# Gate-up weights of every routed expert freed, loaded and awaited in two halves

## The chip, the cores and the metric

One core of a Trainium2 chip runs the kernel. The metric is the time of one execution on the device, in microseconds (us). Three runs of the kernel before gave a median of 1310.89 us (1310.57 to 1313.78).

## What is computed

A trunk of two residual layers over 256 tokens of width 1024, all in float32. Layer 0 mixes tokens by differential attention, layer 1 by a gated linear recurrence (HGRN2). Behind each mixer stands a mixture of experts, and it is there that the change is made:

```python
def swiglu(x, w_gate_up, w_down):
    gate, up = jnp.split(x @ w_gate_up, 2, axis=-1)
    return (jax.nn.silu(gate) * up) @ w_down

for layer in range(DEPTH):                       # DEPTH = 2
    h = diff_attention(x, ...) if layer % 2 == 0 else hgrn2(x, ...)
    x = layer_norm(ALPHA * x + h, ...)
    idx, w = route(x, w_router[layer], bias[layer])   # 8 of 64 experts for each token
    h = routed_experts(x, idx, w, w_gate_up[layer], w_down[layer]) \
        + swiglu(x, ws_gate_up[layer], ws_down[layer])
    x = layer_norm(ALPHA * x + h, ...)
```

An expert has a gate-up matrix of 1024 x 512 (2048 KB) and a down matrix of 256 x 1024 (1024 KB). All 64 experts of a layer are used, so each layer reads 64 x 3 MB of expert weights from HBM, whatever the routing.

## The kernel before

**Groups and turns.** The experts of a layer are taken in 26 groups (`GROUPS`). Two groups of two experts come first: experts 0 to 3, whose places are fixed, so that their weights can be fetched before the routing is known. Then come 12 turns (`TURNS`) of five experts, in the order of their load. A turn has a wide group of three experts (slots 0, 1, 2, with 64, 32 and 32 columns of tokens) and an odd group of two (slots 3, 4, with 64 columns each). Each slot is one buffer for a gate-up and one for a down matrix: slot 0 lies in `stream`, slots 1 and 2 in `w_gu` and `w_dn`, slots 3 and 4 in `odd`. So a group's weights can be fetched only once TensorE has read those of the same slots one turn earlier.

**A group on TensorE.** `gather` brings the group's tokens together, `gate_up` multiplies them with the gate-up weights (J = 8 steps over the contraction, in each one matmul for a tile of columns), `turn_hidden` transposes the hidden values, `down` multiplies them with the down weights in two halves of the output columns, and `scatter` adds the result into the layer's sum in PSUM. The function `step` interleaves these, and the parts of the next group, in an order written out by hand. A gate-up matrix lies in its buffer with the 8 blocks of 512 columns side by side; step j reads block j alone.

**Who loads.** All transfers are issued by SyncE (SP), in program order, on one queue that 16 DMA engines drain. `load_fixed` fetches the first two groups, `load_first_turn` the first turn, `load_group` the groups of turns 2 to 11 in a loop (`it` from 1 to 10), and `load_last_turn` the twelfth. `load_group` (L425) waits on the semaphore `gu_ps`, which TensorE raises at the end of each `gate_up`, then issues whole gate-up matrices (L432), one DMA each, then waits on `dn_ps` and issues the down matrices (L435).

**Halves where they are already used.** In the first turn slots 3 and 4 are loaded in two halves: the first one on `half_ps`, which TensorE raised in the middle of the second fixed group's `gate_up`. In the last turn `load_gate_halves` issues a gate-up matrix as two DMAs, both after `gu_ps`, and `gate_up` waits for the second half (`tail_gu_in`) in its middle.

```python
for j in range(J):
    if last and j == J // 2:
        for s in slots:
            pe.wait_ge(tail_gu_in[s], 16 * (g // GROUPS + 1))
```

**Between the layers' experts** lie the mixers, the normalisations and the routing, which the change does not touch.

Of the kernel before, what the change touches and what calls it, by code (L numbers as in the profile page):

```python
# [18 lines left out]
J = D // P  # L19
# [9 lines left out]
NE, NG, TOPG, TOPK = 64, 8, 4, 8  # L29
# [7 lines left out]
TURN = 5  # L37
TURNS = (NE - FIXED) // TURN
GROUPS = 2 + 2 * TURNS
# [95 lines left out]
def build_trunk(nc, x_in, attn_w_in, attn_w_out, attn_lambda, attn_subln, hgrn_w_in, hgrn_w_out,  # L135
# [7 lines left out]
    def sem(name):  # L143
        return ctx.enter_context(nc.semaphore(name))

    with ctx:
# [30 lines left out]
        GU, DN = J * 2 * FF, FT * D  # L177

        def gate_up_of(slot):

            if slot == 0:
                return stream[:, 0, :]
            return w_gu[:, slot - 1, :] if slot < 3 else odd[:, (slot - 3) * GU:(slot - 2) * GU]
# [102 lines left out]
        gu_in = [sem(f"gu_in{s}") for s in range(5)]  # L286
        ln2_in = sem("ln2_in")
        first_in = sem("first_in")
        tail_gu_in, tail_dn_in = ([sem(f"tail_{n}_in{s}") for s in range(5)] for n in ("gu", "dn"))
        dn_in = [sem(f"dn_in{s}") for s in range(5)]  # L290
        out_stored = sem("out_stored")
        x_ready, x_split = sem("x_ready"), sem("x_split")
# [56 lines left out]
        def _(sp):  # L349
# [41 lines left out]
            def load_first_turn(layer):  # L391

                g = layer * GROUPS + 2
                sp.wait_ge(order_ok, layer + 1)
                e = [FIXED] + [expert_at(FIXED + i) for i in range(1, TURN)]

                def piece(s, i, n):
                    cols = slice(i * GU // n, (i + 1) * GU // n)
                    sp.dma_start(gate_up_of(s)[:, cols], expert_gu(layer, e[s])[:, cols]).then_inc(gu_in[s], 16)

                for i in range(4):
                    if i < 3:
                        sp.wait_ge(quarter_ps, 3 * layer + i + 1)
                    else:
                        sp.wait_ge(gu_ps, g - 1)
                    for s in (1, 2):
                        piece(s, i, 4)
                for i in range(2):
                    if i < 1:
                        sp.wait_ge(half_ps, layer + 1)  # L410
                    else:
                        sp.wait_ge(gu_ps, g)
                    for s in (3, 4):
                        piece(s, i, 2)
                sp.wait_ge(sh_ps, TT * (layer + 1))
                piece(0, 0, 1)
                sp.dma_start(sh_down, shared_w_down[layer].rearrange("(p j) n -> p (j n)", j=FT)).then_inc(sdn_in, 16)
                sp.wait_ge(dn_ps, 2 * g - 2)
                for s in (1, 2):
                    sp.dma_start(down_of(s), expert_dn(layer, e[s])).then_inc(dn_in[s], 16)  # L420
                sp.wait_ge(dn_ps, 2 * g)
                for s in (3, 4):
                    sp.dma_start(down_of(s), expert_dn(layer, e[s])).then_inc(dn_in[s], 16)

            def load_group(layer, it, u):  # L425

                g = it * 2 + (layer * GROUPS + 2 + u)
                slots = (0, 1, 2) if u == 0 else (3, 4)
                e = {s: expert_at(it * TURN + (FIXED + s)) for s in slots}
                sp.wait_ge(gu_ps, g - 1)  # L430
                for s in slots:
                    sp.dma_start(gate_up_of(s), expert_gu(layer, e[s])).then_inc(gu_in[s], 16)  # L432
                sp.wait_ge(dn_ps, g * 2 - 2)
                for s in slots:
                    sp.dma_start(down_of(s), expert_dn(layer, e[s])).then_inc(dn_in[s], 16)  # L435

            def load_gate_halves(layer, g, slots):

                e = {s: expert_at(NE - TURN + s) for s in slots}
                sp.wait_ge(gu_ps, g - 1)  # L440
                for part_, landed in enumerate((gu_in, tail_gu_in)):
                    cols = slice(part_ * GU // 2, (part_ + 1) * GU // 2)
                    for s in slots:
                        sp.dma_start(gate_up_of(s)[:, cols], expert_gu(layer, e[s])[:, cols]).then_inc(landed[s], 16)
                return e

            def load_last_turn(layer):

                g = layer * GROUPS + GROUPS - 2
                e = load_gate_halves(layer, g, (0, 1, 2))  # L450
                sp.wait_ge(dn_ps, 2 * g - 2)
                for s in (0, 1, 2):
                    sp.dma_start(down_of(s), expert_dn(layer, e[s])).then_inc(dn_in[s], 16)
                g += 1
                e = load_gate_halves(layer, g, (3, 4))
                sp.wait_ge(dn_ps, 2 * g - 2)
                for half, landed in enumerate((dn_in, tail_dn_in)):
                    cols = slice(half * BANK, (half + 1) * BANK)
                    for s in (3, 4):
                        dst, src = (v.rearrange("p (f n) -> p f n", f=FT)[:, :, cols] for v in (down_of(s), expert_dn(layer, e[s])))  # L460
                        sp.dma_start(dst, src).then_inc(landed[s], 16)
# [18 lines left out]
            for layer in range(DEPTH):  # L480
# [40 lines left out]
                s = OV[layer]  # L521
# [19 lines left out]
        def _(pe):  # L541
# [226 lines left out]
                                  start=(tt == 0), stop=(tt == TT - 1))  # L768
                t.then_inc(xg_ps, 1)

            def gate_up(g, u, slots, turns, halves=False, last=False, bank=5):
                pe.wait_ge(xg_ev, 3 * g + (4, 1)[u])
                for s in slots:
                    pe.wait_ge(gu_in[s], turns[s])
                tiles = [(s, a, a + LIGHT) for s, a in zip((slots[0],) + slots, range(0, P, LIGHT))] if len(slots) == 3 else \
                        [(s, a, a + SLOTS) for s, a in zip(slots, range(0, P, SLOTS))]
                for j in range(J):
                    if last and j == J // 2:
                        for s in slots:
                            pe.wait_ge(tail_gu_in[s], 16 * (g // GROUPS + 1))  # L780
                    for s, a, b in tiles:
                        t = pe.matmul(ps[a:b, bank, :], xg[:, u, j, a:b],  # L782
                                      gate_up_of(s)[:, j * BANK:(j + 1) * BANK],
                                      start=(j == 0), stop=(j == J - 1))
                    if halves and j == J // 2 - 1:
                        t.then_inc(half_ps, 1)
                t.then_inc(gu_ps, 1)

# [48 lines left out]
            def experts(layer):  # L837
# [97 lines left out]

                def gates_of(it):

                    return [it * 16 + 16 * (TURNS * layer + 1)] + [it * 16 + 16 * ((TURNS + 4) * layer + 5)] * 2 \
                        + [it * 16 + 16 * ((TURNS + 2) * layer + 3)] * 2

                def downs_of(it):

# [2 lines left out]
                def first_groups():  # L945

                    g = base
                    gates = [None] + [16 * ((TURNS + 4) * layer + 1)] * 2 + [16 * ((TURNS + 2) * layer + 1)] * 2
                    downs = downs_of(-1)
                    gather(g, 0, bank=1)  # L950
                    turn_table()
# [9 lines left out]
                        gate_up_quarter(g, q, gates)  # L961
                    pe.wait_ge(gates_ok, layer + 1)
                    turn_pick(g, 0, ((0, 2), True))
                    gate_up(g + 1, 1, (3, 4), gates, halves=True, bank=7)
                    turn_list()
                    turn_pick(g + 1, 1, ((2, 2), False))
                    pe.wait_ge(shT_ev, TT * layer + 1)
# [16 lines left out]
                    scatter(g + 1, 1, 0)  # L984
                    turn_pick(g + 2, 0, ((FIXED, 3), False))

                def step(it, u, closing=False, last=False):

                    g = it * 2 + (base + 2 + u)
                    slots, gates, downs = ((0, 1, 2), (3, 4))[u], gates_of(it), downs_of(it)  # L990
                    ahead = u == 1 and not last
                    gate_up(g, u, slots, gates, last=closing)
                    if ahead:
                        gather(g + 1, 0)
                    if not last:
                        scatter(g - 1, 1 - u, 1)
                    turn_hidden(g, u)
                    if ahead:
                        gather(g + 1, 1)
                    if u == 0:  # L1000
                        turn_pick(g + 1, 1, ((it * TURN + (FIXED + 3), 2), False))
                    down(g, u, 0, slots, downs)
                    if ahead:
                        gather(g + 1, 2)
                    down(g, u, 1, slots, downs, last)
                    if ahead:
                        gather(g + 1, 3)
                    scatter(g, u, 0, last=last)
                    if ahead:
                        turn_pick(g + 1, 0, ((it * TURN + (FIXED + TURN), 3), False))  # L1010
# [68 lines left out]
                steps(SHARED_AT, RESIDUAL_AT)  # L1079
                residual()  # L1080
                steps(RESIDUAL_AT, TURNS - 1)
                step(TURNS - 1, 0, closing=True)
                scatter(base + GROUPS - 2, 0, 1)
                overflow()
                step(TURNS - 1, 1, closing=True, last=True)
                scatter(base + GROUPS - 1, 1, 1, last=True)


# [10 lines left out]
            n = 14  # L1099
# [928 lines left out]
```

## Time and profile before

| | |
|---|---|
| median of 3 runs | 1310.89 us (1310.57 to 1313.78) |
| the profiled execution, its own time | 1311.98 us |
| its span, first to last instruction | 1309.6 us |
| TensorE matmul busy | 1226.4 us, 94% |
| VectorE / ScalarE busy | 290.2 us / 342.5 us |
| bytes moved by DMA | 455.07 MB, mean 347 GB/s |
| mean granted TensorE clock | 0.983 |

The span is 2.4 us shorter than the execution's own time, because something lies around the first and the last instruction. A busy TensorE is not one at its peak, since matmuls are pipelined and their ends are modelled. The DMA share is the mean busy share of the 16 DMA engines. It can come out at 1.01 or slightly more, since one packet's record can overlap the next.

### The profile page before, as it was taken

What the parts mean: (1) busy time and instruction counts of PE and PEld (TensorE: products, weight loads), DVE (VectorE), ACT (ScalarE), POOL (GpSimd) and SP (SyncE); (2) the same over time, 40 slices, a digit from 0 to 9 for tenths busy, and PEclk for the clock granted to TensorE, in tenths of its full rate; (3) what the DMA queues carried; (4) which work ended last, traced back from release to release, by engine and by line L of the source; (5) the groups of instructions that cost most, each with busy time, mean ns of one, the idle gap of its engine ahead of it and who ended that gap; (6) DMA issues with size and microseconds to landing.
All of it is one profiled execution on the core that took longest, in us unless ns stands there. A gap on an engine that the chain in (4) does not pass through costs nothing.

```text
span 1309.6 us, 19342 instructions
## 1 busy us (share of the span) xinstructions
PE 1226.4 (94%) x7421; PEld 621.6 (47%) x7422; DVE 290.2 (22%) x671; ACT 342.5 (26%) x881; POOL 0.2 (0%) x4
## 2 busy tenths in 40 slices
PE   9998999999999888999999989999999998888996
PEld 5454554444444443444478555544444444344442
DVE  1233541101111111111305923511111111111013
ACT  1233323222222222222114532232222222222221
POOL 0000000000000000000000000000000000000000
PEclk9999999999999998999999999999999999999899
DMA  8363679999999999999853337699999999999995
GB/s 291 129 272 113 239 266 375 425 423 426 425 423 426 428 425 425 424 426 419 331 213 130 129 119 280 248 369 426 428 423 423 425 427 424 425 425 424 426 419 205
DMA packets 64767, 455.07 MB, mean 347 GB/s; under 512 B 5824, under 2 KB 6224, under 8 KB 30672
## 3 DMA queue, kind: packets, MB, share of 16 engines
q1 hardware_dynamic: 64720, 454.41, 84.8%
q8 instruction: 34, 0.56, 0.2%
q14 instruction: 13, 0.11, 0.0%
HBM read 453.34 MB, written 1.05 MB: 347 GB/s over the span
## 4 chain that ended last, share of the span: by engine, by line
PE 66%; DMA 26%; DVE 2%; ACT 2%; issue 1%; SPq 1%; DVEq 0%
PE ps L782 21%; DMA odd<-in_moe_w_gate_up 19%; PE ps L575 9%; PE ps L821 8%; PE ps L753 5%; PE ps L602 4%; PE ps L586 4%; DMA w_dn<-in_moe_w_down 4%; PE ps L832 4%; DMA w_gu<-in_moe_w_gate_up 2%; PE ps L843 2%; PE ps L932 1%; DMA stream<-in_hgrn_w_in 1%; PE ps L797 1%; PE ps L921 1%
## 5 line engine op out<-in xcount | busy, mean ns | idle before, releaser
L1193 ACT ACTIVATE work<-ps 128x256 f32<-128x256 f32 (+3 forms) x252 | 119.8, 477 | 609.2 <-PE ps L782 422.8
L782 PE MATMUL ps<-odd,work 128*64 128x512 f32 x832 | 198.4, 632 | 31.3 <-DMA odd<-in_moe_w_gate_up 30.9
L782 PE MATMUL ps<-stream,work 128*32 128x512 f32 x768 | 171.1, 598 | 12.6 <-DMA w_gu<-in_moe_w_gate_up 8.5
L782 PE MATMUL ps<-w_gu,work 128*32 128x512 f32 x768 | 171.1, 598 | 0.0
L575 PE MATMUL ps<-stream,xT 128*128 128x512 f32 x320 | 142.8, 597 | 0.3 <-ACT xT L1193 0.2
L1858 DVE TENSOR_TENSOR y_lo<-ps,y_hi 128x512 fp32r<-128x512 f32 x104 | 72.0, 692 | 302.2 <-ACT y_hi L1193 302.2
L782 PEld LDWEIGHTS ps<-odd,work 128*64 128x64 f32 x832 | 67.3, 145 | 149.5 <-issue 149.5
L1853 DVE SCALAR_TENSOR_TENSOR work<-work,small,ps 128x256 f32<-128x256 f32 x52 | 25.0, 480 | 477.3 <-ACT work L1193 462.8
L753 PE MATMUL ps<-pick,x_hi 128*128 128x256 f32 x416 | 114.3, 307 | 0.0
L753 PEld LDWEIGHTS ps<-pick,x_hi 128*128 128x128 f32 x416 | 78.9, 190 | 58.9 <-issue 58.9
L753 PE MATMUL ps<-pick,x_lo 128*128 128x256 f32 x416 | 103.5, 282 | 0.0
L782 PEld LDWEIGHTS ps<-stream,work 128*32 128x32 f32 x768 | 50.2, 110 | 112.2 <-issue 111.9
L821 PE MATMUL ps<-odd,work 128*64 128x512 f32 x416 | 100.3, 604 | 0.9 <-ACT work L1193 0.9
L1193 ACT ACTIVATE y_hi<-ps 128x512 fp32r<-128x512 f32 x104 | 62.2, 598 | 130.0 <-PE ps L821 130.0
L821 PE MATMUL ps<-stream,work 128*32 128x512 f32 x384 | 87.0, 593 | 8.4 <-ACT work L1193 6.9
L821 PE MATMUL ps<-w_dn,work 128*32 128x512 f32 (+1 forms) x416 | 94.4, 595 | 0.0
L575 PEld LDWEIGHTS ps<-stream,xT 128*128 128x128 f32 x320 | 58.9, 190 | 69.5 <-issue 67.5
L832 PE MATMUL ps<-y_hi,place 128*128 128x512 f32 x208 | 87.5, 421 | 1.2 <-DVE y_lo L1858 1.2
L832 PE MATMUL ps<-y_lo,place 128*128 128x512 f32 x208 | 82.3, 396 | 0.0
L753 PEld LDWEIGHTS ps<-pick,x_lo 128*128 128x128 f32 x416 | 79.1, 190 | 0.4 <-issue 0.4
L832 PEld LDWEIGHTS ps<-y_hi,place 128*128 128x128 f32 x208 | 39.1, 188 | 49.3 <-issue 38.6
L602 PE MATMUL ps<-stream,odd 128*128 128x512 f32 x128 | 58.0, 608 | 1.2 <-issue 0.8
(224 smaller groups left out, 1063.3 us busy)
## 6 DMA issues: line engine op xcount, KB each, us to landing
w_gu<-in_moe_w_gate_up SPq DMA_DIRECT2D x44, 2048.0 KB, 22.9
odd<-in_moe_w_gate_up SPq DMA_DIRECT2D x44, 2048.0 KB, 24.4
w_dn<-in_moe_w_down SPq DMA_DIRECT2D x52, 1024.0 KB, 25.5
odd<-in_moe_w_down SPq DMA_DIRECT2D x48, 1024.0 KB, 22.2
stream<-in_moe_w_gate_up SPq DMA_DIRECT2D x22, 2048.0 KB, 16.6
stream<-in_moe_w_down SPq DMA_DIRECT2D x24, 1024.0 KB, 23.9
odd<-in_moe_w_gate_up SPq DMA_DIRECT2D x16, 1024.0 KB, 17.1
stream<-in_hgrn_w_in SPq DMA_DIRECT2D x8, 2048.0 KB, 8.1
```

The lines of the kernel that those rows point to most:

```text
L575: t = pe.matmul(ps[:, unit_bank(n), :], xT[:, j, tt * P:(tt + 1) * P], w[:, j, :], start=(j == 0), stop=(j == J - 1))
L586: t = pe.matmul(ps[:, n % 4, i * SEQ:(i + 1) * SEQ], w[:, j, c:c + P], xT[:, j, :], start=(j == 0), stop=(j == J - 1))
L602: t = pe.matmul(ps[:, tt * HALVES + c, :], oT[:, h, tt * P:(tt + 1) * P], w[:, h, :], start=(h == 0), stop=(h == HEADS - 1))
L753: t = pe.matmul(ps[:, bank, i * 2 * P:(i + 1) * 2 * P].rearrange("p (u c) -> p u c", u=2), half[:, tt, j, :], pick[:, :, tt, :], start=(n ...
L782: t = pe.matmul(ps[a:b, bank, :], xg[:, u, j, a:b], gate_up_of(s)[:, j * BANK:(j + 1) * BANK], start=(j == 0), stop=(j == J - 1))
L797: t = pe.matmul(ps[a:a + SLOTS, 5, :], xg[:, 0, j, a:a + SLOTS], gate_up_of(s)[:, j * BANK:(j + 1) * BANK], start=(j == 0), stop=(j == J - 1))
L821: t = pe.matmul(ps[a:b, 5 + 2 * half, :], hidT[:, u, f, a:b], down_of(s)[:, at:at + BANK], start=(f == 0), stop=(f == FT - 1))
L832: t = pe.matmul(ps[:, tt * HALVES + half, :], place[:, u, tt * P:(tt + 1) * P], y[:, half, :], start=first and y is y_hi, stop=last and y ...
L843: t = pe.matmul(ps[:, SHARED_BANK[tt], :], xT[:, j, tt * P:(tt + 1) * P], w[:, j * BANK:(j + 1) * BANK], start=(j == 0), stop=(j == J - 1))
L1193: return nc.scalar.activation(out_, in_, func, **kw)
L1853: stt(out=hid[:, u, :], in0=silu[:, u, :], scalar=gate_slot[:, u:u + 1], in1=ps[:, bank, FF:2 * FF], op0=ALU.mult, op1=ALU.mult).then_inc( ...
L1858: tt_op(y_lo[:, half, :], ps[:, 5 + 2 * half, :], y_hi[:, half, :].bitcast(F32), ALU.subtract).then_inc(ylo_ok, 1)
```

## The change

Every routed group's gate-up weights go in halves. TensorE raises `half_ps` in the middle of every `gate_up` (not only of one). SP waits on it, issues the first halves of the slots (blocks 0 to 3 of each expert, 1024 KB), then waits on `gu_ps` and issues the second halves. `gate_up` waits for the first halves at its start and for the second ones (`gu_rest_in`) in its middle. Slot 0 of the first turn is issued as two halves one behind the other. The fixed experts, the shared expert, all down weights and the arithmetic stay as they are.

```diff
@@ load_first_turn
                 def piece(s, i, n):
                     cols = slice(i * GU // n, (i + 1) * GU // n)
-                    sp.dma_start(gate_up_of(s)[:, cols], expert_gu(layer, e[s])[:, cols]).then_inc(gu_in[s], 16)
+                    sp.dma_start(gate_up_of(s)[:, cols], expert_gu(layer, e[s])[:, cols])\
+                      .then_inc(gu_in[s] if i < n // 2 else gu_rest_in[s], 16)
...
-                piece(0, 0, 1)
+                for i in range(2):
+                    piece(0, i, 2)
...
+            def gate_halves(layer, g, before, slots, e):
+
+                for i, landed in enumerate((gu_in, gu_rest_in)):
+                    cols = slice(i * GU // 2, (i + 1) * GU // 2)
+                    if i == 0:
+                        sp.wait_ge(half_ps, before)
+                    else:
+                        sp.wait_ge(gu_ps, g - 1)
+                    for s in slots:
+                        sp.dma_start(gate_up_of(s)[:, cols], expert_gu(layer, e[s])[:, cols]).then_inc(landed[s], 16)
+
             def load_group(layer, it, u):
...
-                sp.wait_ge(gu_ps, g - 1)
-                for s in slots:
-                    sp.dma_start(gate_up_of(s), expert_gu(layer, e[s])).then_inc(gu_in[s], 16)
+                gate_halves(layer, g, it * 2 + (layer * (GROUPS - 1) + u), slots, e)
...
@@ load_last_turn
-                e = load_gate_halves(layer, g, (0, 1, 2))
+                e = {s: expert_at(NE - TURN + s) for s in range(TURN)}
+                gate_halves(layer, g, layer * (GROUPS - 1) + GROUPS - 4, (0, 1, 2), e)
...
@@ gate_up
                 for j in range(J):
-                    if last and j == J // 2:
+                    if rest and j == J // 2:
                         for s in slots:
-                            pe.wait_ge(tail_gu_in[s], 16 * (g // GROUPS + 1))
+                            pe.wait_ge(gu_rest_in[s], rest[s])
...
-                    if halves and j == J // 2 - 1:
+                    if j == J // 2 - 1:
                         t.then_inc(half_ps, 1)
```

SP's queue, in the loop of `load_group`, the odd group (slots 3 and 4). Before, one wait and two whole matrices (4096 columns a partition):

```order
L432 ISA [waits gu_ps]
L432 DMA odd<-in_moe_w_gate_up 128x4096
L432 ISA
L432 DMA odd<-in_moe_w_gate_up 128x4096
L433 ISA
L435 ISA [waits dn_ps]
L435 DMA odd<-in_moe_w_down 128x2048
```

The same place after the change:

```order
L436 ISA [waits half_ps]
L436 DMA odd<-in_moe_w_gate_up 128x2048
L436 ISA
L436 DMA odd<-in_moe_w_gate_up 128x2048
L436 ISA [waits gu_ps]
L436 DMA odd<-in_moe_w_gate_up 128x2048
L436 ISA
L436 DMA odd<-in_moe_w_gate_up 128x2048
L444 ISA
L446 ISA [waits dn_ps]
L446 DMA odd<-in_moe_w_down 128x2048
```

The order of the bytes on the queue has stayed: first halves, second halves, down weights, then the next group. The first two transfers have moved ahead, to the middle of the `gate_up` that frees them, and a matrix is two DMAs of 2048 columns a partition.

TensorE, the same group's `gate_up` in the loop of `step`. Before:

```order
L782 MATMUL ps<-odd,work 64x512 [waits gu_in4,gu_in3]
L782 MATMUL ps<-odd,work 64x512 x15
L747 REGISTER_ALU
L749 ISA [waits pick_ok]
L753 MATMUL ps<-pick,x_hi 128x256 [waits xg_ev]
```

After:

```order
L784 MATMUL ps<-odd,work 64x512 [waits gu_in4,gu_in3,xg_ev]
L784 MATMUL ps<-odd,work 64x512 x7
L784 MATMUL ps<-odd,work 64x512 [waits gu_rest_in4,gu_rest_in3]
L784 MATMUL ps<-odd,work 64x512 x7
L749 REGISTER_ALU
```

The 16 matmuls are the same; a wait for the second halves has come between the first eight and the last eight, and nothing else has moved.

## Rows read from the trace of the kernel before

**Rows 1.** The page's slices: 40 equal parts of the span.
```profile
PE   9998999999999888999999989999999998888996
...
DMA  8363679999999999999853337699999999999995
GB/s 291 129 272 113 239 266 375 425 423 426 425 423 426 428 425 425 424 426 419 331 213 130 129 119 280 248 369 426 428 423 423 425 427 424 425 425 424 426 419 205
```
**Rows 2.** Windows over turns 2 to 12 of each layer: engines, clock, DMA share, GB/s.
```profile
224.00:618.00 394.00, 368.44 (x2276) 173.73 (x2268) 49.10 (x99) 95.20 (x265) 0.00 (x0) 0.98 1.01 424
883.00:1277.00 394.00, 368.65 (x2276) 174.01 (x2268) 49.11 (x99) 95.08 (x264) 0.00 (x0) 0.98 1.01 424
```
**Rows 3.** Chain that ended last, layer 0, three turns: start us, us, what.
```profile
379.28 26.39 DMA odd<-in_moe_w_gate_up
...
405.81 8.80 PE ps L782 x32
...
415.30 27.38 DMA odd<-in_moe_w_gate_up
...
442.81 8.80 PE ps L782 x32
...
452.30 27.36 DMA odd<-in_moe_w_gate_up
```
**Rows 4.** DMA in one turn, 405.7 to 442.7 us.
```profile
DMA packets 1441, 15.74 MB, mean 425 GB/s; under 512 B 160, under 2 KB 160, under 8 KB 160
```
**Rows 5.** DMA where only 8 KB packets ran: 1252 to 1278, 596 to 617, 1255 to 1276 us.
```profile
DMA packets 1500, 10.90 MB, mean 419 GB/s; under 512 B 169, under 2 KB 169, under 8 KB 169
...
DMA packets 1205, 8.80 MB, mean 419 GB/s; under 512 B 132, under 2 KB 132, under 8 KB 132
...
DMA packets 1203, 8.78 MB, mean 418 GB/s; under 512 B 131, under 2 KB 131, under 8 KB 131
```
**Rows 6.** Windows around the start of turn 2, both layers, then five single microseconds.
```profile
216.00:228.00 12.00, 11.67 (x97) 4.57 (x90) 1.17 (x2) 2.81 (x9) 0.00 (x0) 1.00 0.76 294
875.00:887.00 12.00, 11.69 (x97) 4.54 (x90) 1.17 (x2) 2.83 (x9) 0.00 (x0) 1.00 0.77 294
...
218.00:219.00 1.00, 1.00 (x16) 0.31 (x12) 0.00 (x0) 0.00 (x0) 0.00 (x0) 1.00 1.02 426
219.00:220.00 1.00, 1.00 (x12) 0.27 (x8) 0.00 (x0) 0.00 (x0) 0.00 (x0) 1.00 0.55 213
220.00:221.00 1.00, 1.00 (x16) 0.27 (x8) 0.00 (x0) 0.00 (x0) 0.00 (x0) 1.00 0.18 74
221.00:222.00 1.00, 1.00 (x10) 0.49 (x3) 0.00 (x0) 0.39 (x1) 0.00 (x0) 1.00 0.06 25
222.00:223.00 1.00, 0.99 (x6) 0.53 (x4) 0.48 (x1) 0.00 (x0) 0.00 (x0) 1.00 1.03 197
```
**Rows 7.** SP's issues around the start of turn 2 of layer 0.
```profile
212.25 0.85 SPq L423 DMA_DIRECT2D odd<-in_moe_w_down  x2
221.73 0.34 SPq L432 DMA_DIRECT2D stream<-in_moe_w_gate_up  x1
222.25 0.85 SPq L432 DMA_DIRECT2D w_gu<-in_moe_w_gate_up  x2
227.65 0.33 SPq L435 DMA_DIRECT2D stream<-in_moe_w_down  x1
```
**Rows 8.** Chain: the first turn's wide gate-up, layer 0 and layer 1.
```profile
214.51 7.01 PE ps L782 x64
...
873.50 7.00 PE ps L782 x64
```
**Rows 9.** The page's DMA issues, KB each, us to landing.
```profile
w_gu<-in_moe_w_gate_up SPq DMA_DIRECT2D x44, 2048.0 KB, 22.9
odd<-in_moe_w_gate_up SPq DMA_DIRECT2D x44, 2048.0 KB, 24.4
...
stream<-in_moe_w_gate_up SPq DMA_DIRECT2D x22, 2048.0 KB, 16.6
```
**Rows 10.** Waits of SP's own queue: us in total, times, longest.
```profile
SPq L432 <- PE ps L782: 312.4, 40, 14.2
```
**Rows 11.** Timeline, TensorE's first matmuls behind a DMA: [idle before <-releaser].
```profile
405.81 8.78 PE L782 MATMUL ps<-odd,work 128*64 128x512 f32 x32 [2.08 <-DMA odd<-in_moe_w_gate_up]
...
479.79 7.09 PE L782 MATMUL ps<-odd,work 128*64 128x512 f32 x32 [3.00 <-DMA odd<-in_moe_w_gate_up]
...
590.73 7.09 PE L782 MATMUL ps<-odd,work 128*64 128x512 f32 x32 [1.49 <-DMA odd<-in_moe_w_gate_up]
...
618.17 0.62 PE L821 MATMUL ps<-stream,work 128*32 128x512 f32 x2 [0.73 <-DMA w_dn<-in_moe_w_down]
```
**Rows 12.** Window where TensorE's granted clock fell.
```profile
406.00:408.00 2.00, 2.00 (x6) 0.60 (x5) 0.00 (x0) 0.00 (x0) 0.00 (x0) 0.53 1.01 418
```
**Rows 13.** Chain at the end of each layer's experts.
```profile
589.32 28.71 DMA w_dn<-in_moe_w_down
...
624.75 7.10 PE ps L782 x32
...
1251.16 25.97 DMA w_dn<-in_moe_w_down
```

More of the change, by code:

```diff
@@ L288, in build_trunk @@
         first_in = sem("first_in")
-        tail_gu_in, tail_dn_in = ([sem(f"tail_{n}_in{s}") for s in range(5)] for n in ("gu", "dn"))
+        gu_rest_in, tail_dn_in = [sem(f"gu_rest_in{s}") for s in range(5)], [sem(f"tail_dn_in{s}") for s in range(5)]
         dn_in = [sem(f"dn_in{s}") for s in range(5)]
@@ L409, in load_first_turn @@
                     if i < 1:
-                        sp.wait_ge(half_ps, layer + 1)
+                        sp.wait_ge(half_ps, layer * (GROUPS - 1) + 1)
                     else:
@@ L435, in load_group @@
                     sp.dma_start(down_of(s), expert_dn(layer, e[s])).then_inc(dn_in[s], 16)
[L437 to L445, printed above, removed]
             def load_last_turn(layer):
                 g = layer * GROUPS + GROUPS - 2
-                e = load_gate_halves(layer, g, (0, 1, 2))
+                e = {s: expert_at(NE - TURN + s) for s in range(TURN)}
+                gate_halves(layer, g, layer * (GROUPS - 1) + GROUPS - 4, (0, 1, 2), e)
                 sp.wait_ge(dn_ps, 2 * g - 2)
@@ L454, in load_last_turn @@
                 g += 1
-                e = load_gate_halves(layer, g, (3, 4))
+                gate_halves(layer, g, layer * (GROUPS - 1) + GROUPS - 3, (3, 4), e)
                 sp.wait_ge(dn_ps, 2 * g - 2)
@@ L769, in turn_pick, with gate_up @@
                 t.then_inc(xg_ps, 1)
-            def gate_up(g, u, slots, turns, halves=False, last=False, bank=5):
+            def gate_up(g, u, slots, turns, rest=None, bank=5):
                 pe.wait_ge(xg_ev, 3 * g + (4, 1)[u])
@@ L936, in gates_of, with rests_of @@
                 def gates_of(it):
-                    return [it * 16 + 16 * (TURNS * layer + 1)] + [it * 16 + 16 * ((TURNS + 4) * layer + 5)] * 2 \
-                        + [it * 16 + 16 * ((TURNS + 2) * layer + 3)] * 2
+                    return [it * 16 + 16 * (TURNS * layer + 1)] + [it * 16 + 16 * ((TURNS + 2) * layer + 3)] * 2 \
+                        + [it * 16 + 16 * ((TURNS + 1) * layer + 2)] * 2
+                def rests_of(it):
+                    return [it * 16 + 16 * (TURNS * layer + 1)] + [it * 16 + 16 * ((TURNS + 1) * layer + 2)] * 2 \
+                        + [it * 16 + 16 * (TURNS * layer + 1)] * 2
                 def downs_of(it):
@@ L947, in first_groups @@
                     g = base
-                    gates = [None] + [16 * ((TURNS + 4) * layer + 1)] * 2 + [16 * ((TURNS + 2) * layer + 1)] * 2
+                    gates = [None] + [16 * ((TURNS + 2) * layer + 1)] * 2 + [16 * ((TURNS + 1) * layer + 1)] * 2
                     downs = downs_of(-1)
@@ L963, in first_groups @@
                     turn_pick(g, 0, ((0, 2), True))
-                    gate_up(g + 1, 1, (3, 4), gates, halves=True, bank=7)
+                    gate_up(g + 1, 1, (3, 4), gates, bank=7)
                     turn_list()
@@ L985, in first_groups, with step @@
                     turn_pick(g + 2, 0, ((FIXED, 3), False))
-                def step(it, u, closing=False, last=False):
+                def step(it, u, last=False):
                     g = it * 2 + (base + 2 + u)
@@ L991, in step @@
                     ahead = u == 1 and not last
-                    gate_up(g, u, slots, gates, last=closing)
+                    gate_up(g, u, slots, gates, rests_of(it))
                     if ahead:
@@ L1081, in experts @@
                 steps(RESIDUAL_AT, TURNS - 1)
-                step(TURNS - 1, 0, closing=True)
+                step(TURNS - 1, 0)
                 scatter(base + GROUPS - 2, 0, 1)
                 overflow()
-                step(TURNS - 1, 1, closing=True, last=True)
+                step(TURNS - 1, 1, last=True)
                 scatter(base + GROUPS - 1, 1, 1, last=True)
```

## The prediction

> **What bounds the kernel now.** Look at the slices first [rows 1]: TensorE is at 8 or 9 tenths nearly everywhere, which tells nothing, since matmuls are pipelined. The GB/s line tells more. It stands at 423 to 428 in two long blocks, the two layers' experts. The windows over turns 2 to 12 confirm it [rows 2]: for 394 us in each layer the 16 DMA engines are busy at 1.01 and move 424 GB/s, while TensorE has 25 us without a matmul. Then the chain of waits [rows 3]: a DMA of 26 to 27 us, the odd group's gate-up, the next DMA. It reads like a loop "gate-up frees the buffer, the load follows, gate-up waits", which an earlier issue would shorten. The packet count says otherwise [rows 4]: in one turn (405.7 to 442.7) the engines move 15.74 MB, just that turn's five experts, without a pause. The 27 us are time in the queue, not in flight. What bounds turns 6 to 12 is how fast the engines drain packets; earlier turns run ahead on TensorE's pace, but the engines are full there too, so every microsecond in which they idle or work slower before the last turn's down weights land comes out at the layer's end. The chain's last DMA is just that, w_dn of turn 12 [rows 13].
>
> So two questions decide: does the change fill time in which the engines stood idle, and does it make their work longer?
>
> **Gain: the gap before turn 2.** The only hole lies at the first turn's end [rows 6]. The engines run out of packets at 219 and are back only behind 222, because SP waits for the wide gate-up to end (214.51 + 7.01 = 221.52 [rows 8]) and issues at 221.73 [rows 7]. The 12 us from 216 to 228 move 294 GB/s in place of 425: 12 x (1 - 294/425) = 3.7 us of transfer lost. Layer 1 has the same row, 294 GB/s, another 3.7. By busy share it is less, (1.01 - 0.76) x 12 = 3.0 and 2.9, since restarting packets count as busy while they move little; I take the bytes, 7.4 in all, for that slow restart goes as well if the queue never empties. With the change the first halves are issued at half of that gate-up: 214.51 + 3.5 + 0.2 = 218.2. They begin about as late behind the issue as now (221.73 to some 222.7, so about 1.0): 219.2. The engines start to run dry at 219, so a little is left; I take 0.35 a layer, from the 0.45 share missing in 219 to 220 and a part of the next us. The first halves are 3 x 1.05 MB, 7.4 us of work at 425 GB/s, longer than the 3.5 us to the second halves. **Gain: 7.4 - 0.7 = 6.7 us**; ends 5.2 (5.9 by share, less 0.7) and 7.4 (gap fully closed).
>
> **Cost: twice the packets.** A packet is one partition's row of a matrix: 1441 - 160 = 1281 in a turn, or 10 matrices x 128 [rows 4], 16 KB each for gate-up and 8 KB for down. Halves make it 15 x 128 = 1920, all of 8 KB. The price of a packet comes from two rows. A mixed turn: 37.0 us x 16 engines / 640 pairs = 925 ns for one 16 KB and one 8 KB packet. The stretches in which the last turn's halves and 8 KB down rows ran alone [rows 5]: 26 us x 16 / (1500 - 169) = 312.5 ns, then 21 x 16 / 1073 = 313.1 and 21 x 16 / 1072 = 313.4. Two 8 KB packets in place of a 16 KB one therefore cost 2 x 312.5 - (925 - 312.5) = 12.5 ns more. I take the longest stretch. The upper end is 313.4, which gives 15.2 ns. The lower end: if the count there is out by 4 packets at its edges, the 312.5 are 0.9 less, and the price, which holds them three times, is 9.7 ns. Experts changed: w_gu 44 less 4 fixed, odd 44 less 4, stream 22, so 102 [rows 9]; the two of slot 0 in the first turn lie ahead of the gap and only fill it. 100 experts x 128 / 16 = 800 pairs an engine x 12.5 ns = **10.0 us**; ends 7.8 and 12.2.
>
> The Trainium skill ("DMA: Bandwidth & Descriptors", the measured table in Bandwidth) puts the floor of many small packets at about 10.5 ns each; by it the cost would be an estimated 8.4 us and the sum +1.7 us.
>
> **Edits that cost nothing, and their cover.** SP issues ten gate-up DMAs a turn in place of five, some 0.5 us each [rows 7]: 2.5 us, under its waits for TensorE of 312.4 us in 40 groups, 7.8 each [rows 10]; without that cover the queue's backlog of over 20 us would still hide it. The down weights stand behind the second halves, which leave when the whole matrices left before. TensorE's new mid-gate-up wait finds its data landed in the turns where TensorE sets the pace. In later turns it stops for the second half, but has done the first half earlier: 3.5 us ahead at its end. That frees buffers sooner and only lengthens the queue; what is late next is still the packets. At the layer's end TensorE is only 0.73 us ahead of the down weights [rows 11], and grows that lead. The tail behind them was in halves already and stays.
>
> **Sum.** -6.7 + 10.0 = **+3.3 us**: 1311.98 + 3.3 = 1315.3 for the profiled execution, whose time stands 1.1 us above the median; 1310.89 + 3.3 = **1314.2 us** as the median. Its own range: low -7.4 + 7.8 = +0.4, high -5.2 + 12.2 = +7.0, so 1311.3 to 1317.9. Runs of this kernel spread some 3 us, and 0.3%, 3.9 us, is about what a measurement can tell from no change; the sum lies just within.
>
> **Rivals.**
> - *Packets are free.* If the 16 KB packets are paced by something other than their number, the cost goes and the gap's gain stays: 1310.9 - 6.7 = 1304.2. For: the page's blocks all read about 425. Against: three stretches of 8 KB packets read 418 and 419 [rows 5]. 0.10.
> - *The clock falls in the tail.* TensorE went from 2.4 GHz to 1.2 (0.53 in 406 to 408 [rows 12]) after it stood idle for 2.08 us, and its gate-up took 8.78 us for 7.09; after 3.00 and 1.49 us idle it did not [rows 11]. With halves its idle time in the last turn comes in pieces of about 1.5 to 2 us, in mid gate-up and before turn 12's down, where it was 0.73. If the clock falls behind that last wait, the tail grows by 8.78 - 7.09 = 1.7 us a layer: 1314.2 + 1.7 to 3.4 = 1315.9 to 1317.6. 0.10.
> - *The gap stays, packets cost.* If the first halves start too late, nothing is won: 1310.9 + 10.0 = 1320.9, slower. It decides if issue to first packet takes over 3 us; [rows 6, 7] show about 1. 0.06.
> - *Each DMA pays a start.* A restart costs 3.7 - 3.0 = 0.7 us at the gap; paid by each of 102 added DMAs it is 71 us, 1382. Against: the stretches of [rows 5] are made of 1024 KB DMAs and show no such loss. 0.01. The same table in the Trainium skill gives 341 GB/s for a 1 MB transfer and 425 for 16 MB, and by it a turn would be an estimated 46 us; the trace disagrees with 419 GB/s on 1024 KB transfers.
> - *It changes nothing*: price and gain equal. 0.02.
>
> **How the numbers follow.** The forecast holds 0.71: with its ends about a third of it is above 3.9 us (0.23), the rest within (0.48). Clock: 0.09 slower, 0.01 same. The gap that stays, 0.06, and starts, 0.01, slower. Packets free, 0.10, and 0.01 of the last, faster. Faster 0.11, same 0.50, slower 0.39. The range 1310.0 to 1318.0 takes the forecast's ends and nearly all of the clock's case, and leaves out 0.10 below and 0.08 above.
>
> **What would show it.** The window 216 to 228 at 400 GB/s or more, with issues from 218.2. 1920 packets a turn, 37.5 us from odd landing to odd landing where it was 37.0. Each layer's last w_dn landing at -3.35 + 5.0 = +1.65 us from its start of experts. TensorE's idle time in smaller pieces, the same tail. Turns still of 37.0 us would make the cost wrong; a hole at 219 would make the gain wrong; a lower clock behind the last w_dn landing would be the clock's case.

## The result, and the profile after

| | median, us | ratio to before (95% interval) | in us |
|---|---|---|---|
| before | 1311.74 | | |
| the change | 1316.13 | 1.0026 (1.0015 to 1.0037) | +3.4 (+2.0 to +4.9) |
| the change, timed again with the later experiments | 1317.14 (before 1312.76) | 1.0032 (1.0022 to 1.0042) | +4.2 (+2.9 to +5.5) |

The forecast was +3.3 us and a range from 1310.0 to 1318.0. The kernel became slower by just about the 0.3% that a measurement can tell.

The page of the changed kernel, its slices (compare [rows 1]):

```profile
PE   9998999999999888888999989999999998888886
...
DMA  8362679999999999999853337699999999999994
GB/s 289 128 280 104 235 263 417 420 420 420 421 419 421 420 421 421 420 421 420 323 214 129 129 122 281 247 414 420 420 420 421 419 420 421 420 421 420 421 419 189
```

Both terms of the sum can be seen in one line. The slice in which turn 2 begins went from 375 and 369 GB/s to 417 and 414: the gap is gone. Every slice behind it went from some 425 to 420: the engines work, as before, without a pause, but deliver less. The windows (span's stretch, engines, clock, DMA share, GB/s) say it without the slices' edges:

```profile
216.00:228.00 12.00, 11.85 (x102) 4.13 (x94) 1.17 (x2) 3.06 (x13) 0.00 (x0) 1.00 1.00 408
875.00:887.00 12.00, 11.87 (x98) 4.79 (x100) 0.56 (x2) 3.58 (x15) 0.00 (x0) 1.00 1.01 408
...
224.00:620.00 396.00, 363.42 (x2280) 169.33 (x2279) 49.08 (x99) 96.46 (x270) 0.00 (x0) 1.00 1.01 420
883.00:1280.00 397.00, 364.98 (x2290) 170.37 (x2286) 49.56 (x100) 95.57 (x266) 0.00 (x0) 1.00 1.01 420
```

294 GB/s became 408 around the start of turn 2 [rows 6], and 424 became 420 for the rest [rows 2]. SP's timeline shows why the first is so:

```profile
213.05 0.85 SPq L425 DMA_DIRECT2D odd<-in_moe_w_down  x2
219.10 0.34 SPq L436 DMA_DIRECT2D stream<-in_moe_w_gate_up  x1
219.63 1.81 SPq L436 DMA_DIRECT2D w_gu<-in_moe_w_gate_up  x2
222.52 0.33 SPq L436 DMA_DIRECT2D stream<-in_moe_w_gate_up  x1
```

The gate-up began at 215.32 in this execution, 0.8 us later than before, so 219.10 is 3.8 us behind its start, where it was 7.2 [rows 7, 8]. TensorE's timeline shows the turn's new length:

```profile
442.91 3.65 PE L784 MATMUL ps<-odd,work 128*64 128x512 f32 x16 [1.34 <-DMA odd<-in_moe_w_gate_up]
...
592.56 3.65 PE L784 MATMUL ps<-odd,work 128*64 128x512 f32 x16 [1.36 <-DMA odd<-in_moe_w_gate_up]
```

These are second halves of the odd gate-up, four turns apart: 149.65 / 4 = 37.41 us, where a turn took 37.0 [rows 3]. TensorE now stops in the middle of the gate-up (1.34 us) as well as ahead of it, and its first half is done when the second lands. And the packets, in 240 to 600 us (the kernel before moved 152.96 MB in 14233 of them there):

```profile
DMA packets 20763, 151.24 MB, mean 420 GB/s; under 512 B 2307, under 2 KB 2307, under 8 KB 2307
```

### The profile page after: what moved, and what is told of

Its sections match the earlier page's. It is cut to its first block, busy times and chain, and to the rows that moved or that the text cites. A ratio compares the mean times of both kernels' runs of the same rounds, so it can differ in the third digit from the quotient of the medians.

```text
span 1314.6 us, 19696 instructions
## 1 busy us (share of the span) xinstructions
PE 1215.4 (92%) x7421; PEld 612.0 (47%) x7422; DVE 290.1 (22%) x671; ACT 342.5 (26%) x881; POOL 0.2 (0%) x4
## 4 chain that ended last, share of the span: by engine, by line
PE 60%; SPq 22%; DMA 10%; issue 3%; DVE 2%; ACT 2%; DVEq 0%
PE ps L784 15%; SPq L436 14%; PE ps L577 9%; PE ps L823 8%; SPq L446 6%; PE ps L755 5%; PE ps L604 4%; PE ps L588 4%; DMA w_dn<-in_moe_w_down 4%; PE ps L834 4%; DMA odd<-in_moe_w_gate_up 2%; DMA w_gu<-in_moe_w_gate_up 2%; PE ps L845 2%; SPq L388 1%; PE ps L934 1%
## 5 line engine op out<-in xcount | busy, mean ns | idle before, releaser
L784 PE MATMUL ps<-odd,work 128*64 128x512 f32 x832 | 186.8, 596 | 15.9 <-DMA odd<-in_moe_w_gate_up 15.7
L784 PEld LDWEIGHTS ps<-odd,work 128*64 128x64 f32 x832 | 61.3, 137 | 128.1 <-issue 127.9
L823 PE MATMUL ps<-odd,work 128*64 128x512 f32 x416 | 100.3, 604 | 0.9 <-ACT work L1200 0.9
```

The lines of the kernel that those rows point to most:

```text
L784: t = pe.matmul(ps[a:b, bank, :], xg[:, u, j, a:b], gate_up_of(s)[:, j * BANK:(j + 1) * BANK], start=(j == 0), stop=(j == J - 1))
L823: t = pe.matmul(ps[a:b, 5 + 2 * half, :], hidT[:, u, f, a:b], down_of(s)[:, at:at + BANK], start=(f == 0), stop=(f == FT - 1))
```

## The experiments

Most of them are read by one stretch, since the rest of the program drifts by 1 to 3 us between executions, whatever the kernel. It goes from the first matmul of the first turn's wide gate-up to the first matmul of the last turn's wide `down`. The timeline has the start 0.06 us ahead of the chain's piece in [rows 8]:

```profile
214.45 0.62 PE L782 MATMUL ps<-stream,work 128*32 128x512 f32 x2
```

Before, the stretch is 618.17 - 214.45 = 403.72 us in layer 0 and 403.84 in layer 1. In all kernels of the table that `down` waits for the last w_dn, so the stretch ends with a landing. In some of the later kernels it does not, and there the stretch ends when TensorE gets to it. The means of all profiled layers:

| kernel | stretch, us, each layer | mean | against before | MB moved in it |
|---|---|---|---|---|
| before | 403.72, 403.84 | 403.78 | | 169.85 |
| the change (two executions) | 405.33, 406.11, 405.64, 405.64 | 405.68 | +1.90 | 170.31 |
| late halves (two) | 407.87, 407.68, 407.98, 407.65 | 407.80 | +4.02 | 169.94 |
| signal after six steps (two) | 406.47, 406.12, 406.03, 406.04 | 406.17 | +2.39 | 169.90 |

**The packets' price alone: late halves.** The first halves wait for the whole gate-up too.

```diff
                     if i == 0:
-                        sp.wait_ge(half_ps, before)
-                    else:
                         sp.wait_ge(gu_ps, g - 1)
```

> The change, but both halves leave SP only when the whole gate-up has ended, so nothing is issued earlier than before. Theory (the queue is full, its time is the packets' sum, the early issue only fills the gap before turn 2): the gap is back, the window 216 to 228 near 294 GB/s, the cost of the packets stays: about +10 us on the kernel before (+7.8 to +12.2), 6.7 slower than the change. Rival (the early issue matters in every turn, since it shortens a loop): over 20 us slower than before. Rival (the cost lies in the early issue, not in the packets): no slower than before.

Measured: ratio 1.0059 (1.0045 to 1.0073), +7.7 us. Once more, beside the change:

> The late halves once more. Theory: +8 us on before (the packets alone), so 4 to 5 above the change, which is then the gain of closing the gap (predicted: 6.7).

Measured: 1.0066 (1.0051 to 1.0081), +8.7 us (before 1312.76, this 1321.95), 4.5 us above the change. The gap is back:

```profile
216.00:228.00 12.00, 11.87 (x98) 4.51 (x90) 1.41 (x3) 2.92 (x9) 0.00 (x0) 1.00 0.77 300
```

So the early issue matters at one place, not in every turn (over 20 us was the rival), and the cost lies in the halves themselves. Both terms are smaller than forecast: cost 2 x 4.02 = 8.0 us for 10.0, gain 2 x (407.80 - 405.68) = 4.2 us for 6.7.

**The change itself once more,** as the base of these differences:

> The changed kernel itself, once more, beside the other three on one chip, so that the two terms can be read as differences. Theory: +3 to +4 us on before.

Measured: +4.2 us.

**The gain without the cost: early halves once.** The kernel before, with halves for the wide group of turn 2 alone. TensorE waits for both halves at the start of that gate-up.

```diff
+            def load_early(layer):
+                g = layer * GROUPS + 4
+                e = {s: expert_at(TURN + FIXED + s) for s in (0, 1, 2)}
+                for i in range(2):
+                    cols = slice(i * GU // 2, (i + 1) * GU // 2)
+                    if i == 0:
+                        sp.wait_ge(half_ps, 2 * layer + 2)
+                    else:
+                        sp.wait_ge(gu_ps, g - 1)
+                    for s in (0, 1, 2):
+                        sp.dma_start(gate_up_of(s)[:, cols], expert_gu(layer, e[s])[:, cols])\
+                          .then_inc(gu_in[s] if i else early_in[s], 16)
...
-                steps(0, SHARED_AT)
+                step(0, 0, halves=True)
+                step(0, 1)
+                step(1, 0, early=True)
+                step(1, 1)
```

> The kernel before with early halves at one place only, the wide group of turn 2 in each layer, where the gap is; TensorE waits for both halves at the start of that gate-up, and its first four steps are written out in place of a loop. Theory: the gain without the cost: -6.7 us from the gap, +0.6 for the 2 x 3 x 8 packet pairs at 12.5 ns, so about -6 us (1305.5 if before is 1311.5), range -4.5 to -7. Rival (something else than the queue sets the layer's end, such as TensorE's own chain with its 0.73 us of slack): under 2 us faster.

Measured: 0.9957 (0.9944 to 0.997), -5.6 us. Again, beside the change:

> The kernel with early halves in turn 2 alone, once more. Theory: -4 to -5 us on before, 8 below the change.

Measured: 0.9951 (0.9935 to 0.9967), 1306.50 us for 1312.76, -6.4 us, and 10.6 us below the change beside it. This is the fastest kernel of the study. Its windows in the second profile:

```profile
216.00:228.00 12.00, 11.85 (x92) 4.47 (x86) 2.60 (x6) 2.92 (x9) 0.00 (x0) 1.00 1.01 412
...
224.00:618.00 394.00, 370.00 (x2292) 173.43 (x2284) 49.73 (x100) 95.65 (x265) 0.00 (x0) 0.98 1.01 424
```

The gap closed and the rate stayed at 424. But its stretch is only 1.9 us a layer shorter than before in this profile (401.86, 401.95) and 0.2 and 0.9 in the first; that is 3.7 us at best, and the rest of the 6.4 lies elsewhere.

The stretch is short of the gain for a reason of its own. Only in layer 1 of the second profile does the last `down` wait for w_dn (0.74 us). In the other three layers TensorE comes later than the weights. There turn 11's odd gate-up stood idle for 3.13 to 3.14 us and then took 10.01 or 8.78 us, where it takes 7.09 at 2.4 GHz [rows 11]. From the chain of the first profile, layer 0:

```profile
589.01 10.01 PE ps L805 x32
...
618.33 0.39 ACT work L1219
618.72 0.04 issue
618.76 3.68 PE ps L844 x32
```

TensorE had been only 0.73 us ahead of w_dn before. So the rival of this run, TensorE's own chain, came true in part: it does not undo the gain, but in three of four layers it sets the layer's end.

**Where the rest lies: steps written out.** Only the edit of `steps(0, SHARED_AT)` above, without any early halves.

> The kernel before with nothing changed but TensorE's first four steps written out in place of a loop, as in the kernel with early halves in turn 2 alone. Its two profiles lack two waits of 1.23 and 1.47 us in layer 1's mixer that those of before and of the change have (TensorE waited for nothing that the profile shows), and their time between the two layers' experts is 2 to 2.7 us shorter. Theory (the longer program of TensorE moves those waits out of the way): about 2.3 us faster than before, both waits gone. Rival (early halves did that): within 0.8 us of before, both waits there.

Measured: 0.9993 (0.9983 to 1.0004), -0.9 us (-2.2 to +0.5). In the chain of the kernel before, in layer 1's mixer, stand these pieces of over 0.5 us in which TensorE or VectorE waited for nothing that the profile shows:

```profile
753.62 1.23 issue
764.61 1.47 issue
779.51 0.57 issue
784.00 0.82 issue
```

and in that of this kernel only these two of that length:

```profile
777.62 0.57 issue
782.10 0.82 issue
```

The first two are gone, and the time from the last `down` to the next layer's first gate-up is 871.53 - 618.08 = 253.45 us for 255.26, 1.8 less. The timing bears out about half of it, and its interval holds zero. What TensorE waited for at these points, no view shows; that it has to do with where its program lies is only argued. The waits also vary between executions of one program: late halves shows one of them (1.17 us) in its first profile and both (1.33 and 1.37) in its second. At least one stands in each of the eleven profiles without written-out steps, and neither in the three with them. Of the 6.4 us, some 1 to 2 may thus belong to the written-out steps.

**Does the layer's end follow the mean of the DMA engines, or the last one: six of eight steps.** The early signal comes 1.75 us later (`bank == 7` is the second fixed group, whose signal stays).

```diff
-                    if j == J // 2 - 1:
+                    if j == (J // 2 - 1 if bank == 7 else 5):
                         t.then_inc(half_ps, 1)
```

> The change, but TensorE raises the early signal of every routed group after six of its eight gate-up steps, 0.9 us (of 3.5) a quarter later each, so the first halves leave 1.75 us later than in the change: first packets near 221.0 us in place of 219.2. Theory M (a layer's end follows the mean of the 16 DMA engines, so every engine's idle time before turn 2 counts): the mean idle of 219.2 to 221.0 comes back, (0.45 + 0.82) us a layer, about 2.5 us slower than the change (6 slower than before). Theory L (it follows the last of the engines, which in the kernel before run dry one after another from 219 to 222): the last engine loses nothing by it, so within 0.8 us of the change (3 to 4 slower than before).

Measured: 1.0041 (1.0025 to 1.0057), +5.4 us, and beside the change:

> The early signal after six of eight steps, once more beside the change. Theory M (mean of the engines): 2.5 us above the change. Theory L (last engine): under 0.8 above it. Its first timing put it 2.0 above the change, but against other runs of before.

Measured: 1.004 (1.0025 to 1.0054), +5.3 us (before 1312.76), 1.1 above the change by the ratios and 0.3 by the medians. The timings alone do not decide. The stretches are clearer: 406.17 against 405.68 is 0.5 us a layer, where the mean of the engines forecasts 1.3. The window shows that the mean did lose that much, 358 GB/s for the change's 408:

```profile
216.00:228.00 12.00, 11.86 (x92) 4.53 (x86) 2.60 (x6) 2.92 (x9) 0.00 (x0) 1.00 0.92 358
```

(408 - 358) / 420 x 12 = 1.4 us of all engines' time, and 0.5 in the landing. The bytes close the account. In its stretch the change moved 170.31 MB, 0.41 more than this kernel and 0.37 more than late halves. That is 0.9 to 1.0 us of transfer that was already past the last w_dn when that landed, as it would be if some engines were ahead of the slowest.

**What an added DMA costs, and what an added packet: two splits by rows.** In turns 2 to 11 a matrix goes as two DMAs of 64 partitions with rows of 16 KB: more DMAs, no more packets. TensorE waits for both at the start. Turn 12 is as in late halves.

```diff
+                sp.wait_ge(gu_ps, g - 1)
+                for i, landed in enumerate((gu_in, gu_rest_in)):
+                    rows_ = slice(i * P // 2, (i + 1) * P // 2)
+                    for s in slots:
+                        sp.dma_start(gate_up_of(s)[rows_, :], expert_gu(layer, e[s])[rows_, :]).then_inc(landed[s], 16)
```

> As the kernel with late halves, but in turns 2 to 11 a matrix is split by partitions: two DMAs of 64 rows of 16 KB each in place of two of 128 rows of 8 KB. As many DMAs, but no more packets in those turns than in the kernel before. TensorE waits for both at the gate-up's start. Theory (the price is per packet): within 1 us of before, turns of 37.0 us. Rival (the price is per DMA): as late halves, about +10 us, turns of 37.5 us.

Measured: 2049.74 us, ratio 1.5535 (1.5491 to 1.5579), a miss of both theories. The engines were busy at 1.01 but moved 231 GB/s:

```profile
240.00:600.00 360.00, 198.46 (x1048) 85.33 (x1046) 22.25 (x45) 42.60 (x119) 0.00 (x0) 0.77 1.01 231
```

The second try takes the even and then the odd partitions, `slice(i, P, 2)`:

> As row_halves (two DMAs of 64 rows of 16 KB each, both after the whole gate-up), but the first DMA takes the even and the second the odd partitions, so that each spreads over all 128 partitions' range. Theory (row_halves was slow since its DMAs wrote to one half of the partitions at a time, packets of 1289 ns; the price in question is per packet): 16 KB packets of about 614 ns again, within 1 us of before. Rival (any DMA over 64 partitions is slow): near 2000 us again. Rival (price per DMA): about 8 us slower than before.

Measured: 1.0013 (0.9998 to 1.0027), +1.7 us (-0.3 to +3.5), at 424 GB/s in 405.7 to 442.7 us. So DMAs over 64 neighbouring partitions nearly halve the rate, and DMAs over 64 partitions spread from 0 to 127 do not. Adding 100 DMAs without packets costs 1.7 us or less: in the layer where `down` waits for w_dn the stretch is 404.06 us for 403.84. The same number of DMAs with 12,800 packets more costs 8.

**Twice the packets again: quarters.** The change with each half as two DMAs of 4 KB rows, in turn 12 and for slots 0, 3 and 4 of the first turn as well.

```diff
                     for s in slots:
-                        sp.dma_start(gate_up_of(s)[:, cols], expert_gu(layer, e[s])[:, cols]).then_inc(landed[s], 16)
+                        for k in (2 * i, 2 * i + 1):
+                            cols = slice(k * GU // 4, (k + 1) * GU // 4)
+                            sp.dma_start(gate_up_of(s)[:, cols], expert_gu(layer, e[s])[:, cols]).then_inc(landed[s], 16)
```

> The change with each half issued as two DMAs of 512 KB, so gate-up packets of 4 KB. Theory A (a fixed price for each packet, 12.5 ns): 102 experts x 16 further packets an engine x 12.5 ns = 20 us slower than the change, 24 slower than before. Theory B (the price belongs to the 16 KB packet being split and hardly to 8 KB ones: the records of 8 KB packets have a median of 313 ns, those of 4 KB 159): 2 x 159 - 313 = 5 ns each, 8 us slower than the change.

Measured: 1.0143 (1.0127 to 1.0159), +18.8 us, 15.4 above the change. The expectation counted 102 experts; those of turn 12 and slots 3 and 4 of the first turn belong to them too, so 116 are split again, and 116 x 16 = 1856 more packets an engine give 8.3 ns each. With that count theory A forecasts 23 us and theory B 9: the result lies between them, and neither holds.

The steady turns say it more closely. In 240 to 600 us quarters moved 148.73 MB:

```profile
DMA packets 33952, 148.73 MB, mean 413 GB/s; under 512 B 3771, under 2 KB 3771, under 8 KB 27835
```

A turn's 15.73 MB thus take 37.02 us before (152.96 MB in 360 us), 37.44 in the change (151.24) and 38.07 in quarters. From 16 to 8 KB this is 0.42 us for 40 more packets an engine, 10.5 ns each; from 8 to 4 KB it is 0.63 us for 80 more, 7.9 ns each. The stretches give 4.02 us for 400 (late halves), 10.0 ns each, and, for quarters, 413.45 us in the mean, 7.77 above the change for 53 x 16 = 848, 9.2 ns each. The second of these holds a slower start of turn 2 as well, 380 GB/s for the change's 408:

```profile
216.00:228.00 12.00, 11.58 (x97) 4.65 (x90) 1.17 (x2) 2.91 (x9) 0.00 (x0) 1.00 1.00 380
```

So the price is some 10 ns for the first split and some 8 for the second. The Trainium skill ("DMA: Bandwidth & Descriptors", the measured table) has about 10.5 ns a packet as the floor of a 4 KB transfer, which is the time of a whole transfer divided by its 64 packets. The price here is per packet of one engine, so that the two numbers lie close together confirms nothing.

**Does TensorE's split wait help: wait for the whole.** The change, with `if rest and j == (J // 2 if mid else 0)` and mid true in turn 12 alone.

> The change, but in turns 1 to 11 TensorE waits for both halves at the gate-up's start; the early issue and the packets stay. Theory (the DMA queue is full, so that TensorE ends a gate-up 3.5 us earlier only lengthens the queue): within 1 us of the change. The idle time before the gate-ups is again in one piece, so the clock may fall to 1.2 GHz there as in the kernel before, without cost. Rival (the split wait is what holds the loss at 3 us): over 4 us slower than the change.

Measured: 1.0025 (1.0011 to 1.0039), +3.3 us, the same as the change. The queue is full; 3.5 us less of waiting on TensorE buys nothing that the timing shows. In its profile TensorE sets both layers' ends, as with early halves once: turn 11's odd gate-up took 8.78 us behind 3.46 idle, and `down` waits for no DMA.

```profile
592.23 8.78 PE L784 MATMUL ps<-odd,work 128*64 128x512 f32 x32 [3.46 <-DMA odd<-in_moe_w_gate_up]
```

The stretches are 406.33 and 406.87 us, 0.9 above the change in the mean.

## Why the prediction was right or wrong

- **The bound.** Right for both kernels compared. The engines are at 1.01, the turns got longer as the packets' price says, and neither the earlier issue in full turns (late halves) nor the split wait (wait for the whole) shows in the timings beyond the gap. The bound is a near one: before, TensorE waits only 0.73 us for the last w_dn [rows 11], and it took over in some layers of early halves once and wait for the whole.
- **Gain.** The mechanism is right, the term was too big: 6.7 us forecast (5.2 to 7.4), 4.2 by the stretches, 4.5 by the timings, both below its range. The step that failed is "12 x (1 - 294/425) = 3.7 us of transfer lost", which counts the mean of the 16 engines. Late halves show 300 to 307 GB/s in that window at 420 elsewhere, 3.2 to 3.4 us a layer, and 0.35 of it stays: some 3.0 for the mean. The landing that TensorE waits for gained 2.1. In the kernel before the engines run dry one after another from 219 to 222 [rows 6] and start again together; with the gap closed they keep their distance, and the layer waits for the slowest. Six of eight steps and the bytes moved bear this out; which engine is last, no view tells, so this part is argued and not shown.
- **Cost.** The mechanism is right, the term too big: 10.0 us forecast (7.8 to 12.2), 8.0 measured. The price of 12.5 ns was the small difference of large numbers (three times 312.5 less 925), and the bounds given for it (9.7 to 15.2) just hold the 10.0 to 10.5 measured. The estimate beside it, 8.4 us and a sum of +1.7, multiplies one engine's added packets by a time that comes from a whole transfer and all its packets, as said with the quarters. That it lands near 8.0 is chance.
- **Sum.** 6.7 and 10.0 were each some 2 us too large, and the errors cancelled: +3.3 forecast, 8.0 - 4.2 = +3.8 by the stretches, +3.4 and +4.2 timed. The last w_dn landing was to move by +1.65 us a layer and moved by +1.90. The close agreement is partly luck.
- **Edits at no cost.** SP's added issues and the added waits cost nothing that shows.
- **The rival of the clock** came true in part. In the second profile of the change TensorE stood idle for 1.97 us before turn 12's down, as forecast. Its timeline there:

```profile
619.89 0.62 PE L823 MATMUL ps<-stream,work 128*32 128x512 f32 x2 [1.97 <-DMA w_dn<-in_moe_w_down]
```

  The window of the same execution (the granted clock stands behind the busy times) shows 0.50, 1.2 GHz, behind it:

```profile
622.00:624.00 2.00, 2.00 (x12) 0.53 (x8) 0.64 (x1) 0.60 (x1) 0.00 (x0) 0.50 1.00 414
```

  And its chain has the down's length:

```profile
619.89 5.37 PE ps L823 x32
```

  It took 5.37 us for 3.67, in both layers of that execution and in neither of the first one, behind the same idle time (1.98, 1.96 us). So it is 0 or 1.7 us a layer from one execution to the next. Late halves in its second profile has both: the down took 5.37 us behind 1.97 idle in layer 0 and 3.67 behind 1.99 in layer 1.

```profile
622.22 5.37 PE ps L821 x32
...
1287.00 3.67 PE ps L821 x32
```

  With the wait for the whole, TensorE comes later, waits for no DMA there, and its down took 3.69 in both layers. In the change, late halves and six of eight steps together the clock fell behind 3 of 9 such waits of 1.96 to 2.00 us; what decides it, no row shows.
- **Packets are free, the gap stays, each DMA pays a start, nothing changes:** all excluded, by late halves, the window, the split by alternate rows, and the timings.

## What to carry to other kernels

Where DMA engines are busy at 1.0 for hundreds of microseconds, an earlier issue is worth only the holes in that stretch, so look for the holes and repair those alone: here one group's halves gave -6 us (1 to 2 of them perhaps by the written-out steps) and all groups' halves +4. Count the packets of every edit to a load; each cost an engine 8 to 10 ns here. A hole may give back less than the mean rate says, here 2.1 us for 3.0. And look at what stands right behind the bound: with the gap closed, TensorE was the last in some layers.

## What the runs showed of the hardware

- Two DMAs of 64 neighbouring partitions each brought the core from 425 to 231 GB/s, while the engines' busy share stayed at 1.01; two of every other partition ran at 424. The Trainium skill ("DMA: Bandwidth & Descriptors", Rules for kernel authors) advises one transfer of 128 partitions in place of two over disjoint halves, since they share the engines; here the loss was larger than that reason would give, and the choice of the partitions decided it.
- The price of an added packet on one engine was 10.0 to 10.5 ns from 16 to 8 KB and 7.9 to 9.2 ns from 8 to 4 KB.
- TensorE's granted clock fell to 1.2 GHz behind an idle time of 1.97 us and not behind 1.98 in another execution; in one execution of late halves it fell behind 1.97 us and not behind 1.99.
- With four steps of a loop written out, two waits of 1.23 and 1.47 us some 500 us further on, in code that was not touched, are missing in all three profiles. The timing of that edit alone does not tell it from nothing.
